# A hybrid decoder trunk: block 0's gather finished early, routing steps moved into the first expert job, and the loop over expert pairs partly written out

## The chip, the cores and the metric

The kernel runs on one core of one Trainium2 chip. The metric is the device time of one launch in microseconds (us). One core has TensorE (PE, matmuls, with its weight loads apart as PEld), VectorE (DVE), ScalarE (ACT), GpSimd (POOL), SyncE (SP, which here only issues DMAs) and DMA queues.

## The reference

A batch of one sequence, 256 tokens of width 1024, goes through two layers. Layer 0 is a gated recurrent block (RG-LRU) and a dense SwiGLU. Keys, values and forget gates are then projected once, and layer 1 is forgetting attention over them followed by a layer of experts:

```
logits = xn @ router                       # 256 x 8
top_v, top_i = top_k(logits, 2)            # the best two of eight experts
w = softmax(top_v)
for e in range(8):                         # expert SwiGLU, hidden width 3584
    y = y + gate[:, e] * (silu(xn @ w_gate[e]) * (xn @ w_up[e])) @ w_down[e]
```

A last RMSNorm follows. All is float32. The kernel computes an expert only for the tokens that chose it.

## The kernel before, in words

**Tiling.** Tokens are two blocks of 128. Every weight matrix is streamed as units of 1 MB (128 partitions x 2048 floats) through six raw buffers. ScalarE makes the high part of a unit (a rounded copy, line 699 in the expert stage, 429 before it), VectorE the low part (raw minus high, lines 1214 and 777), and TensorE multiplies three times per product (low x high, high x low, high x high; lines 1331 to 1333). SyncE loads unit u as soon as VectorE has finished the low part of unit u - 6.

**The expert stage.** The tokens of each expert are gathered into a job of up to 128. A job has 42 units of 12 matmuls each: gate and up projections in four column groups, and down projections. A second round of eight jobs, for experts with more than 128 tokens, is run only if it is needed; in this input it is not, so there are eight jobs, four pairs. The high and low parts run three units ahead of TensorE (MLEAD). Each engine runs a loop over all pairs but the last, and then the last pair written out (expert_pair(pair, True)); the number of pairs is read from SBUF by a value load (last_pair, which is 3 here). At the end of a job ScalarE copies its result from PSUM to y_sb (line 744) and stores it; near unit 38 the next job's tokens are transposed from tok, whose load ScalarE issues at unit 10 of each job.

**Routing.** For each block of tokens: x is completed by add_half, VectorE forms the mean square, GpSimd its power -0.5 (rstd3, line 365), ScalarE and TensorE make x's transpose and the router's logits (router_half), VectorE picks the best two (choose_two), TensorE counts ranks with a triangular matrix (rank_done, line 1664 for block 1), VectorE turns the rank into the selection matrix sel (first_expert, line 1151). The first expert's tokens are gathered by matmul: for each of eight chunks of 128 features and each block, two matmuls (low and high source) with sel as moving operand (source, lines 1653 and 1654). A bank of PSUM holds two chunks. A start flag on one chunk concerns the whole bank, so before the change a chunk is closed by block 1 before its neighbour is opened. The other experts' tokens go through HBM: GpSimd computes row numbers (13 small steps, lines 377 to 390) and scatters xs_g with four indirect DMAs (line 399); tok_sent counts them.

**The order around the change** is an order written out by hand, engine by engine. TensorE at the end of the routing:

```
for c in (0, 2, 4):
    source(c, 0)
keep_warm(1, 3)
router_half(1, 1)
keep_warm(3, 3)
pe.wait_ge(mask_ready, 2)
```

keep_warm(n) is n float32 matmuls 256 columns wide (two records each, line 1387) whose result is not used. VectorE: choose_two(1), offsets(1), source_lo(1), first_expert(1), counts, then tokens_lo (the low part of the gathered chunks, line 1206), the low parts of the second and third unit of the expert stage, last_slots, token_row(1), and the loop. ScalarE: source_hi(1), the high part of the third unit, tokens_hi (line 689), the exponentials of the gates, and the loop, whose body begins with an activation that loads the table for Silu.

## Time and profile before

| | us |
|---|---|
| median of 3 timed runs | 1405.22 (1404.57 to 1405.4) |
| the profiled execution | 1409.09 |
| its span | 1407.3 |
| TensorE busy | 1382.2 (98%) |
| VectorE busy | 1123.9 (80%) |
| ScalarE busy | 935.5 (66%) |
| GpSimd busy | 55.7 (4%) |
| TensorE's granted clock, mean | 0.996 of full |

The profile is of one execution. Starts and durations in its views are counted from the start of the span. "Idle before" is the time in which an engine stood still ahead of an instruction, with the instruction that released it; "issue" there means that nothing in the profile explains the wait. The expert stage begins at 440.79 us and takes the rest of the span. A matmul's record is longer than the spacing of two matmuls, since they overlap; the cost of one is read from the starts.

### The profile page before, as it was taken

What the parts mean: (1) busy time and instruction counts of PE and PEld (TensorE: products, weight loads), DVE (VectorE), ACT (ScalarE), POOL (GpSimd) and SP (SyncE); (2) the same over time, 40 slices, a digit from 0 to 9 for tenths busy, and PEclk for the clock granted to TensorE, in tenths of its full rate; (3) what the DMA queues carried; (4) which work ended last, traced back from release to release, by engine and by line L of the source; (5) the groups of instructions that cost most, each with busy time, mean ns of one, the idle gap of its engine ahead of it and who ended that gap; (6) DMA issues with size and microseconds to landing.
All of it is one profiled execution on the core that took longest, in us unless ns stands there. A gap on an engine that the chain in (4) does not pass through costs nothing.

```text
span 1407.3 us, 19750 instructions
## 1 busy us (share of the span) xinstructions
PE 1382.2 (98%) x7321; PEld 1182.9 (84%) x7321; DVE 1123.9 (80%) x875; ACT 935.5 (66%) x736; POOL 55.7 (4%) x88
## 2 busy tenths in 40 slices
PE   8989999999999999999999999999999999999997
PEld 7979999979888888888788888888888888888886
DVE  7885544576668898889798888888889888898996
ACT  5853344364656777777777777777777777777774
POOL 2002000002003000000000000000000000003000
PEclk9999999999999999999999999999999999999999
DMA  9447955659444999999999999999999999999992
GB/s 350 163 141 276 361 179 181 190 167 380 159 150 140 422 419 379 407 384 365 337 382 370 361 413 376 369 365 408 374 361 406 372 366 404 390 359 379 421 382 103
DMA packets 148060, 454.26 MB, mean 323 GB/s; under 512 B 7560, under 2 KB 50672, under 8 KB 133648
## 3 DMA queue, kind: packets, MB, share of 16 engines
q1 hardware_dynamic: 139648, 423.65, 80.0%
q0 software_dynamic: 6144, 22.12, 4.0%
q10 hardware_dynamic: 2192, 7.39, 1.3%
q8 instruction: 58, 0.95, 0.3%
q14 instruction: 18, 0.15, 0.0%
HBM read 429.54 MB, written 23.59 MB: 322 GB/s over the span
## 4 chain that ended last, share of the span: by engine, by line
PE 93%; DVE 4%; ACT 2%; issue 1%; DMA 0%; ACTq 0%; DVEq 0%; POOLq 0%; POOL 0%
PE bank L1331 30%; PE bank L1333 29%; PE bank L1332 29%; PE bank L1721 2%; DVE w_lo L777 1%; PE bank L1729 0%; PE bank L1598 0%; ACT w_hi L429 0%; PE bank L1574 0%; PE bank L1551 0%; DMA rows<-in_lru_lambda 0%; DVE rc L922 0%; DVE act_lo L799 0%; PE bank L1429 0%; PE bank L1626 0%
## 5 line engine op out<-in xcount | busy, mean ns | idle before, releaser
L1214 DVE TENSOR_TENSOR w_lo<-raw,w_hi 128x2048 fp32r<-128x2048 f32 x249 | 566.4, 2290 | 74.9 <-ACT w_hi L699 73.8
L699 ACT ACTIVATE w_hi<-raw 128x2048 fp32r<-128x2048 f32 x249 | 475.2, 1918 | 143.6 <-PE bank L1333 131.1
L1331 PE MATMUL bank<-w_hi,act_lo 128*128 128x512 f32 (+1 forms) x752 | 291.7, 388 | 5.2 <-issue 3.2
L1333 PE MATMUL bank<-w_hi,act_hi 128*128 128x512 f32 (+1 forms) x752 | 290.4, 386 | 0.0
L1332 PE MATMUL bank<-w_lo,act_hi 128*128 128x512 f32 (+1 forms) x752 | 289.8, 385 | 0.0
L777 DVE TENSOR_TENSOR w_lo<-raw,w_hi 128x2048 fp32r<-128x2048 f32 x67 | 153.2, 2290 | 95.5 <-ACT w_hi L429 95.2
L1214 DVE TENSOR_TENSOR alt_lo<-raw,alt_hi 128x2048 fp32r<-128x2048 f32 x84 | 192.4, 2290 | 35.9 <-ACT alt_hi L699 35.0
L699 ACT ACTIVATE alt_hi<-raw 128x2048 fp32r<-128x2048 f32 x84 | 161.0, 1917 | 43.5 <-PE bank L1333 38.3
L1331 PEld LDWEIGHTS bank<-w_hi,act_lo 128*128 128x128 f32 x752 | 141.8, 189 | 34.9 <-issue 5.1
L1331 PE MATMUL bank<-act_hi,w_lo 128*128 128x256 f32 x576 | 165.7, 288 | 1.9 <-DVE act_lo L789 1.9
L1333 PEld LDWEIGHTS bank<-w_hi,act_hi 128*128 128x128 f32 x752 | 141.6, 188 | 28.5
L1332 PEld LDWEIGHTS bank<-w_lo,act_hi 128*128 128x128 f32 x752 | 141.6, 188 | 27.9
L1332 PE MATMUL bank<-act_lo,w_hi 128*128 128x256 f32 x576 | 162.9, 283 | 0.0
L1333 PE MATMUL bank<-act_hi,w_hi 128*128 128x256 f32 x576 | 162.8, 283 | 0.0
L429 ACT ACTIVATE w_hi<-raw 128x2048 fp32r<-128x2048 f32 x67 | 128.0, 1912 | 38.0 <-PE bank L1333 38.0
L1331 PE MATMUL bank<-w_hi,hid_lo 128*128 128x512 f32 x376 | 147.7, 393 | 0.0
L1333 PE MATMUL bank<-w_hi,hid_hi 128*128 128x512 f32 x376 | 146.5, 390 | 0.0
L1332 PE MATMUL bank<-w_lo,hid_hi 128*128 128x512 f32 x376 | 146.4, 389 | 0.0
L1331 PEld LDWEIGHTS bank<-act_hi,w_lo 128*128 128x128 f32 x576 | 110.2, 191 | 6.6 <-issue 4.7
L1332 PEld LDWEIGHTS bank<-act_lo,w_hi 128*128 128x128 f32 x576 | 110.4, 192 | 0.4
L1333 PEld LDWEIGHTS bank<-act_hi,w_hi 128*128 128x128 f32 x576 | 110.3, 192 | 0.0
L1331 PE MATMUL bank<-alt_hi,act_lo 128*128 128x512 f32 x240 | 94.8, 395 | 0.8 <-DVE alt_lo L1214 0.8
(295 smaller groups left out, 1654.4 us busy)
## 6 DMA issues: line engine op xcount, KB each, us to landing
raw<-in_moe_w_gu SPq DMA_DIRECT2D x224, 1024.0 KB, 7.4
raw<-in_moe_w_down SPq DMA_DIRECT2D x112, 1024.0 KB, 7.7
raw<-in_mlp_w_gu SPq DMA_DIRECT2D x22, 1024.0 KB, 5.0
raw<-in_mlp_w_down SPq DMA_DIRECT2D x11, 1024.0 KB, 4.9
raw<-in_lru_w_in SPq DMA_DIRECT2D x8, 1024.0 KB, 11.0
tok_rows<-zeros POOLq DMA_DIRECT2D x16, 512.0 KB, 13.8
raw<-in_w_kvf SPq DMA_DIRECT2D x8, 1024.0 KB, 5.3
raw<-in_fox_w_qg SPq DMA_DIRECT2D x8, 1024.0 KB, 5.3
```

The costliest lines, as they stand in the source:

```text
L429: a.activation(w_hi[:, u % SPL, :], raw[:, u % RAW, :], ACT.Copy).then_inc(hi_done, 1)
L699: a.activation(moe_slot(g)[0], raw[:, u % RAW, :], ACT.Copy).then_inc(hi_done, 1)
L777: v.tensor_tensor(w_lo[:, u % SPL, :], raw[:, u % RAW, :], w_hi[:, u % SPL, :].bitcast(f32), ALU.subtract).then_inc(lo_done, 1)
L1214: v.tensor_tensor(lo, raw[:, u % RAW, :], hi.bitcast(f32), ALU.subtract).then_inc(lo_done, 1)
L1331: t_.matmul(dst, l_lo, r_hi, start=start, stop=False)
L1332: t_.matmul(dst, l_hi, r_lo, start=False, stop=False)
L1333: return t_.matmul(dst, l_hi, r_hi, start=False, stop=stop)
L1721: last = t_.transpose(banks2[3][:, n * P:(n + 1) * P], hid_rows[:, n // 2, n % 2, :], ident[:])
```

## The change

- The gather of block 0 is done for all eight chunks before block 1's mask is awaited: the first matmul of each bank is 256 columns wide, with sel in its first half and a blank (zero) matrix in its second, and so opens both chunks of the bank. Four chunks are opened ahead of the last router part, in the place of sel-only matmuls of three chunks and one keep_warm, and four behind it. Block 1 then adds its 16 matmuls.
- VectorE's source_lo(1) is cut into halves with first_expert(1) between them; the low part of the second expert unit is cut into halves, one ahead of choose_two(1), one behind the third and fourth gathered chunk.
- The ranks for the rows and last_slots move from ahead of the expert stage into the first job behind unit k = 2, token_row(1) behind k = 5; ScalarE's exponentials go to k = 1 and the Silu activation of the first pair to k = 2; the first job's token load goes from k = 10 to k = 20.
- The pairs: the first is written out, then a loop over the middle ones (one here), then the last two written out. Before, three were looped and one written out. The semaphores' counts are the same.

```diff
-TOK_LOAD_AT = 10
+TOK_LOAD_AT, FIRST_TOK_LOAD_AT = 10, 20
+FIRST_RANKS_AT, FIRST_ROWS_AT, FIRST_EXP_AT, FIRST_SILU_AT = 2, 5, 1, 2
...
-        last_pair = sb("last_pair", [P, 1], i32)
+        middle_pairs = sb("middle_pairs", [P, 1], i32)
...
-            sel = sb("sel", [P, NT, P], f32r, ffn)
+            sel = sb("sel", [P, NT + 1, P], f32r, ffn)
...
-            pair = pool.value_load(last_pair[0:1, 0:1], min_val=NE // 2 - 1, max_val=NE - 1)
-            pool.wait_ge(y_stored, 32 * pair + 17)
+            middle = pool.value_load(middle_pairs[0:1, 0:1], min_val=NE // 2 - 3, max_val=NE - 3)
+            pool.wait_ge(y_stored, 32 * (middle + 2) + 17)
...
+                first = isinstance(i, int)
+                if not first:
+                    a.activation(scrap[:], ident[:, 0:1], ACT.Silu)
...
-                        if k == TOK_LOAD_AT and not final_job:
+                        if k == (FIRST_TOK_LOAD_AT if first and b == 0 else TOK_LOAD_AT) and not final_job:
...
                         if not (final_job and k + MLEAD >= JU):
                             moe_hi(i, JU * b + k + MLEAD)
+                        if first and b == 0 and k == FIRST_EXP_AT:
+                            exponentials()
+                        if first and b == 0 and k == FIRST_SILU_AT:
+                            a.activation(scrap[:], ident[:, 0:1], ACT.Silu)
...
+            def exponentials():
+                act.wait_ge(v1_ready, 1)
+                for t in range(NT):
+                    a.activation(route[:, 5, t, :], route[:, 0, t, :], ACT.Exp, bias=rcol[:, 0, t:t + 1]).then_inc(e_ready, 1)
+
             act.wait_ge(njobs_ready, 1)
-            pair = act.value_load(last_pair[0:1, 0:1], min_val=NE // 2 - 1, max_val=NE - 1)
-            with act.Fori(0, pair) as i:
-                expert_pair(i, False)
-            expert_pair(pair, True)
+            middle = act.value_load(middle_pairs[0:1, 0:1], min_val=NE // 2 - 3, max_val=NE - 3)
+            expert_pair(0, False)
+            with act.Fori(0, middle) as i:
+                expert_pair(i + 1, False)
+            expert_pair(middle + 1, False)
+            expert_pair(middle + 2, True)
...
-            def source_lo(t):
+            def source_lo(t, part=slice(0, D)):
                 dve.wait_ge(xs_hi_done, t + 1)
-                v.scalar_tensor_tensor(out=src_lo[t], in0=x[:, t, :], scalar=rstd3[:, t:t + 1], in1=src_hi[t].bitcast(f32),
-                                       op0=ALU.mult, op1=ALU.subtract).then_inc(src_ready, 1)
+                v.scalar_tensor_tensor(out=src_lo[t][:, part], in0=x[:, t, part], scalar=rstd3[:, t:t + 1],
+                                       in1=src_hi[t][:, part].bitcast(f32), op0=ALU.mult, op1=ALU.subtract).then_inc(src_ready, 1)
...
-                v.tensor_scalar(sel[:, t, :], iota[:], slot0[:, t:t + 1], None, ALU.is_equal).then_inc(sel_built, 1)
+                v.tensor_scalar(sel[:, 2 * t, :], iota[:], slot0[:, t:t + 1], None, ALU.is_equal).then_inc(sel_built, 1)
...
+            def next_lo(part, last):
+                u = U_MOE + 1
+                dve.wait_ge(hi_done, u + 1)
+                ins = v.tensor_tensor(w_lo[:, u % SPL, part], raw[:, u % RAW, part], w_hi[:, u % SPL, part].bitcast(f32), ALU.subtract)
+                if last:
+                    ins.then_inc(lo_done, 1)
...
@@ -1169,26 +1188,30 @@
             choose_two(0)
             offsets(0)
             source_lo(0)
+            dve.wait_ge(rank_done, 1)
+            v.memset(sel[:, 1, :].bitcast(i32), 0).then_inc(sel_blank, 1)
             first_expert(0)
+            v.tensor_copy(route[:, EQ, 0, :], rank_ps[0])
             dve.wait_ge(unit_used, U_O + 4)
             add_half(1, 1)
             dve.wait_ge(x_added, 12)
             dve.wait_ge(sq3_dve, 2)
             square_part(1, slice(HALF, D), ms3[:, 0, 1:2], ms3[:, 1, 1:2])
+            next_lo(slice(0, UW // 2), False)
             choose_two(1)
             offsets(1)
-            source_lo(1)
+            source_lo(1, slice(0, HALF))
             first_expert(1)
-            v.tensor_copy(route[:, EQ, 0, :], rank_ps[0])
-            v.tensor_copy(route[:, EQ, 1, :], rank_ps[1])
+            source_lo(1, slice(HALF, D))
             dve.wait_ge(total_done, 1)
             link(v.tensor_reduce(njobs_f[:, 0:1], bank[3][:, 0:NE], AX.X, ALU.max))
             link(v.tensor_scalar(njobs_f[:, 1:2], njobs_f[:, 0:1], float(P), float(NE // 2), ALU.is_gt, ALU.mult))
-            v.tensor_scalar(last_pair[:], njobs_f[:, 1:2], float(NE // 2 - 1), None, ALU.add).then_inc(njobs_ready, 1)
-            v.tensor_scalar(rcol[:, 0, :], top8[:, :, 0], -1.0, None, ALU.mult).then_inc(v1_ready, 1)
-            for t in range(NT):
-                last = v.tensor_tensor_scan(prod[:, 0, t, :], ones[:, 0:NE], route[:, MASK, t, :], 0.0, ALU.mult, ALU.add)
-            last.then_inc(ranks_copied, 1)
+            v.tensor_scalar(middle_pairs[:], njobs_f[:, 1:2], float(NE // 2 - 3), None, ALU.add).then_inc(njobs_ready, 1)
+
+            def ranks_for_rows():
+                for t in range(NT):
+                    last = v.tensor_tensor_scan(prod[:, 0, t, :], ones[:, 0:NE], route[:, MASK, t, :], 0.0, ALU.mult, ALU.add)
+                last.then_inc(ranks_copied, 1)
 
...
                             moe_lo(i, JU * b + k + MLEAD)
+                        if first and b == 0 and k == FIRST_RANKS_AT:
+                            ranks_for_rows()
+                            last_slots()
+                        if first and b == 0 and k == FIRST_ROWS_AT:
+                            token_row(1)
...
-            tokens_lo(range(0, 4))
-            split_lo(U_MOE + 1)
+            tokens_lo(range(0, 2))
+            v.tensor_copy(route[:, EQ, 1, :], rank_ps[1])
+            v.tensor_scalar(rcol[:, 0, :], top8[:, :, 0], -1.0, None, ALU.mult).then_inc(v1_ready, 1)
+            tokens_lo(range(2, 4))
+            next_lo(slice(UW // 2, UW), True)
             tokens_lo(range(4, 8))
             split_lo(U_MOE + 2)
-            last_slots()
-            token_row(1)
-            pair = dve.value_load(last_pair[0:1, 0:1], min_val=NE // 2 - 1, max_val=NE - 1)
-            with dve.Fori(0, pair) as i:
-                expert_pair(i, False)
-            expert_pair(pair, True)
+            dve.wait_ge(njobs_ready, 1)
+            middle = dve.value_load(middle_pairs[0:1, 0:1], min_val=NE // 2 - 3, max_val=NE - 3)
+            expert_pair(0, False)
+            with dve.Fori(0, middle) as i:
+                expert_pair(i + 1, False)
+            expert_pair(middle + 1, False)
+            expert_pair(middle + 2, True)
...
-            def source(c, t):
-                dst = bank[4 + c // 2][:, (c % 2) * P:(c % 2 + 1) * P]
-                w = slice(c * P, (c + 1) * P)
-                t_.matmul(dst, src_lo[t][:, w], sel[:, t, :], start=t == 0, stop=False)
-                return t_.matmul(dst, src_hi[t][:, w], sel[:, t, :], start=False, stop=t == NT - 1)
+            def source(c, t, lo, start=False, stop=False):
+                wide = 2 * P if start else P
+                dst = bank[4 + c // 2][:, (c % 2) * P:(c % 2) * P + wide]
+                chosen = sel[:, 0:2, :].rearrange("p c n -> p (c n)") if start else sel[:, 2 * t, :]
+                return t_.matmul(dst, (src_lo if lo else src_hi)[t][:, c * P:(c + 1) * P], chosen, start=start, stop=stop)
+
+            def open_chunks(c):
+                source(c, 0, True, start=True)
+                source(c, 0, False)
+                source(c + 1, 0, True)
+                source(c + 1, 0, False)
 
             pe.wait_ge(src_ready, 1)
+            pe.wait_ge(sel_blank, 1)
             pe.wait_ge(sel_built, 1)
-            for c in (0, 2, 4):
-                source(c, 0)
-            keep_warm(1, 3)
+            open_chunks(0)
+            open_chunks(2)
             router_half(1, 1)
+            open_chunks(4)
+            open_chunks(6)
             keep_warm(3, 3)
             pe.wait_ge(mask_ready, 2)
             t_.matmul(bank[2][:, 0:NE], before[:], m1, start=False, stop=True).then_inc(rank_done, 1)
             t_.matmul(bank[3][:, 0:NE], ones[:, 0:P], m0, start=True, stop=False)
             t_.matmul(bank[3][:, 0:NE], ones[:, 0:P], m1, start=False, stop=True).then_inc(total_done, 1)
             keep_warm(2, 1)
-            pe.wait_ge(src_ready, 2)
             pe.wait_ge(sel_built, 2)
-            source(6, 0)
             for c in range(0, KD, 2):
-                source(c, 1)
-                source(c + 1, 0)
-                source(c + 1, 1).then_inc(gathered, 1)
+                pe.wait_ge(src_ready, 2 + c // 4)
+                source(c, 1, True)
+                source(c, 1, False)
+                source(c + 1, 1, True)
+                source(c + 1, 1, False, stop=True).then_inc(gathered, 1)
...
             pe.wait_ge(njobs_ready, 1)
-            pair = pe.value_load(last_pair[0:1, 0:1], min_val=NE // 2 - 1, max_val=NE - 1)
-            with pe.Fori(0, pair) as i:
-                expert_pair(i, False)
-            expert_pair(pair, True)
+            middle = pe.value_load(middle_pairs[0:1, 0:1], min_val=NE // 2 - 3, max_val=NE - 3)
+            expert_pair(0, False)
+            with pe.Fori(0, middle) as i:
+                expert_pair(i + 1, False)
+            expert_pair(middle + 1, False)
+            expert_pair(middle + 2, True)
```

## Rows read from the trace of the kernel before

**Rows 1.** The page: busy time of TensorE; the chain by engine

```profile
PE 1382.2 (98%) x7321; PEld 1182.9 (84%) x7321; DVE 1123.9 (80%) x875; ACT 935.5 (66%) x736; POOL 55.7 (4%) x88
...
PE 93%; DVE 4%; ACT 2%; issue 1%; DMA 0%; ACTq 0%; DVEq 0%; POOLq 0%; POOL 0%
```

**Rows 2.** Waits of TensorE, 455 to 1407 us (total, times, longest)

```profile
PE bank L1331 <- issue: 3.2, 2, 2.8
```

**Rows 3.** Timeline of TensorE, 433 to 451 us (start us, us, engine, line, operation, [idle before])

```profile
433.71 0.95 PE L1626 MATMUL bank<-rt_g,k_T 128*128 128x8 f32 x8
434.52 1.54 PE L1387 MATMUL bank<-ones 128*128 128x256 f32 x6
...
436.55 1.11 PE L1387 MATMUL bank<-ones 128*128 128x256 f32 x4
437.87 0.30 PE L1653 MATMUL bank<-sel,act_lo 128*128 128x128 f32 x1 [0.20 <-DVE sel L1151]
...
440.79 0.45 PE L1331 MATMUL bank<-w_hi,act_lo 128*128 128x512 f32 x1
...
446.43 0.50 PE L1331 MATMUL bank<-w_hi,act_lo 128*128 128x512 f32 x1
...
449.06 0.39 PE L1333 MATMUL bank<-w_hi,act_hi 128*128 128x512 f32 x1
450.29 0.50 PE L1331 MATMUL bank<-alt_hi,act_lo 128*128 128x512 f32 x1 [0.85 <-DVE alt_lo L1214]
```

**Rows 4.** Timeline of VectorE, 434 to 448 us

```profile
434.70 0.23 DVE L1138 TENSOR_SCALAR route<-bank,rstd 128x8 f32<-128x8 f32 x1 [1.85 <-PE bank L1626]
...
436.05 1.28 DVE L1132 SCALAR_TENSOR_TENSOR alt_lo<-x,rstd,alt_hi 128x1024 fp32r<-128x1024 f32 x1
...
437.43 0.29 DVE L1151 TENSOR_SCALAR sel<-iota,slot 128x128 fp32r<-128x128 f32 x1
...
439.64 1.28 DVE L1206 SCALAR_TENSOR_TENSOR act_lo<-bank,cols,act_hi 128x128 fp32r<-128x128 f32 x4 [1.10 <-ACT act_hi L689]
...
447.95 2.29 DVE L1214 TENSOR_TENSOR alt_lo<-raw,alt_hi 128x2048 fp32r<-128x2048 f32 x1
```

**Rows 5.** Timeline of ScalarE, the gathered chunks' copies

```profile
438.98 2.63 ACT L689 ACTIVATE act_hi<-bank,cols 128x128 fp32r<-128x128 f32 x8 [2.51 <-PE bank L1654]
```

**Rows 6.** Timelines of GpSimd and of VectorE beside it

```profile
432.94 0.55 POOL L365 TENSOR_TENSOR rstd<-ms,neghalf 128x1 f32<-128x1 f32 x1 [8.06 <-DVE ms L1088]
...
1287.29 1.76 POOL L405 TENSOR_TENSOR zeros<-neghalf 128x2 f32<-128x2 f32 x1 [829.61 <-DMA y_rows<-y_sb]
...
1286.71 2.28 DVE L1214 TENSOR_TENSOR alt_lo<-raw,alt_hi 128x2048 fp32r<-128x2048 f32 x1
```

**Rows 7.** Timelines of ScalarE at five of seven job ends

```profile
561.30 1.03 ACT L744 ACTIVATE y_sb<-bank 128x1024 f32<-128x1024 f32 x1 [0.94 <-PE bank L1333]
...
679.97 1.02 ACT L744 ACTIVATE y_sb<-bank 128x1024 f32<-128x1024 f32 x1 [0.93 <-PE bank L1333]
...
803.33 1.03 ACT L744 ACTIVATE y_sb<-bank 128x1024 f32<-128x1024 f32 x1 [0.94 <-PE bank L1333]
...
922.00 1.03 ACT L744 ACTIVATE y_sb<-bank 128x1024 f32<-128x1024 f32 x1 [0.94 <-PE bank L1333]
...
1160.01 1.03 ACT L744 ACTIVATE y_sb<-bank 128x1024 f32<-128x1024 f32 x1 [0.94 <-PE bank L1333]
```

**Rows 8.** TensorE at both jumps; busy time (count) by engine, clock, DMA share, GB/s

```profile
682.57 0.49 PE L1331 MATMUL bank<-w_hi,act_lo 128*128 128x512 f32 x1 [2.77 <-issue]
...
684.00:686.00 2.00, 2.00 (x6) 1.61 (x5) 0.72 (x1) 1.25 (x1) 0.00 (x0) 0.50 0.94 360
...
922.21 0.49 PE L1331 MATMUL bank<-w_hi,act_lo 128*128 128x512 f32 x1 [0.38 <-issue]
```

**Rows 9.** GpSimd's last scatter; the page's DMA rate in 40 slices

```profile
455.78 1.90 POOL L399 DMA_INDIRECT tok_rows<-xs_g,row_i  x1 [0.30 <-issue]
...
GB/s 350 163 141 276 361 179 181 190 167 380 159 150 140 422 419 379 407 384 365 337 382 370 361 413 376 369 365 408 374 361 406 372 366 404 390 359 379 421 382 103
```

More of the change, by code:

```diff
@@ L211, in yoco_kernel @@
         sq3_dve, rstd3_ready, xT_done, xT_copied, total_done, ranks_copied, pool_link = (sem(n) for n in ("sq3_dve", "rstd3_ready", "xT_done", "xT_copied", "total_done", "ranks_copied", "pool_link"))
-        sel_built, gathered, tok_hi_done, tok_lo_done = (sem(n) for n in ("sel_built", "gathered", "tok_hi_done", "tok_lo_done"))
+        sel_built, sel_blank, gathered, tok_hi_done, tok_lo_done = (sem(n) for n in ("sel_built", "sel_blank", "gathered", "tok_hi_done", "tok_lo_done"))
         zeros_ready, tok_blank, y_blank, gmoe_loaded, xsg_ready, rows_ready, tok_sent = (sem(n) for n in ("zeros_ready", "tok_blank", "y_blank", "gmoe_loaded", "xsg_ready", "rows_ready", "tok_sent"))
@@ L305, in _ @@
             sp.wait_ge(njobs_ready, 1)
-            pair = sp.value_load(last_pair[0:1, 0:1], min_val=NE // 2 - 1, max_val=NE - 1)
-            with sp.If(pair > NE // 2 - 1):
+            middle = sp.value_load(middle_pairs[0:1, 0:1], min_val=NE // 2 - 3, max_val=NE - 3)
+            with sp.If(middle > NE // 2 - 3):
                 with sp.Fori(NE, 2 * NE) as j:
@@ L715, in expert_pair @@
             def expert_pair(i, final):
-                a.activation(scrap[:], ident[:, 0:1], ACT.Silu)
+                first = isinstance(i, int)
+                if not first:
+                    a.activation(scrap[:], ident[:, 0:1], ACT.Silu)
                 for b in range(2):
@@ L749, in _ @@
             tokens_hi()
-            act.wait_ge(v1_ready, 1)
-            for t in range(NT):
-                a.activation(route[:, 5, t, :], route[:, 0, t, :], ACT.Exp, bias=rcol[:, 0, t:t + 1]).then_inc(e_ready, 1)
+            def exponentials():
+                act.wait_ge(v1_ready, 1)
+                for t in range(NT):
+                    a.activation(route[:, 5, t, :], route[:, 0, t, :], ACT.Exp, bias=rcol[:, 0, t:t + 1]).then_inc(e_ready, 1)
             act.wait_ge(njobs_ready, 1)
-            pair = act.value_load(last_pair[0:1, 0:1], min_val=NE // 2 - 1, max_val=NE - 1)
-            with act.Fori(0, pair) as i:
-                expert_pair(i, False)
-            expert_pair(pair, True)
+            middle = act.value_load(middle_pairs[0:1, 0:1], min_val=NE // 2 - 3, max_val=NE - 3)
[4 more added lines that the diff above has]
+            expert_pair(middle + 2, True)
             for n, (t, half) in enumerate(((0, 0), (1, 0), (0, 1))):
@@ L1186, in _ @@
             link(v.tensor_scalar(njobs_f[:, 1:2], njobs_f[:, 0:1], float(P), float(NE // 2), ALU.is_gt, ALU.mult))
-            v.tensor_scalar(last_pair[:], njobs_f[:, 1:2], float(NE // 2 - 1), None, ALU.add).then_inc(njobs_ready, 1)
-            v.tensor_scalar(rcol[:, 0, :], top8[:, :, 0], -1.0, None, ALU.mult).then_inc(v1_ready, 1)
-            for t in range(NT):
-                last = v.tensor_tensor_scan(prod[:, 0, t, :], ones[:, 0:NE], route[:, MASK, t, :], 0.0, ALU.mult, ALU.add)
-            last.then_inc(ranks_copied, 1)
+            v.tensor_scalar(middle_pairs[:], njobs_f[:, 1:2], float(NE // 2 - 3), None, ALU.add).then_inc(njobs_ready, 1)
[3 more added lines that the diff above has]
+                last.then_inc(ranks_copied, 1)
             def last_slots():
@@ L1230, in expert_pair @@
             def expert_pair(i, final):
+                first = isinstance(i, int)
                 for b in range(2):
```

## The prediction

> **What bounds the kernel now.** I read the page first. TensorE is busy 98% of the span and carries 93% of the chain of waits [rows 1]; no other engine sets the end. So only two things can move the time: TensorE work that goes, and holes in TensorE's stream that close. Next I read TensorE's waits behind 455 us, the expert stage after its start: the whole list is one line, two holes put down to "issue", 3.2 us together [rows 2]. Everything else that this change can touch lies where the routing ends, between 430 and 451 us, so there I read the timelines engine by engine.
>
> TensorE at the end of the routing [rows 3]: warming matmuls at 436.55, the first gather matmul at 437.87, the first expert matmul at 440.79. Between the last two lie 26 gather matmuls, (440.79 - 437.87) / 26 = 0.112 us each. Then come two late starts. Units are 12 matmuls at 0.227 us, 2.73 us a unit. The matmul at 449.06 should be followed at 449.29; it is followed at 450.29, and the one after a stop has 0.11 more, so 1.11 us; the row names VectorE's low half of the fourth unit. At 446.43 the hole is about 0.19 (0.09 before it, 0.10 behind it). Together 1.30 us.
>
> The job boundaries: ScalarE copies each job's result out (y_sb) once per job, so its starts are a ruler [rows 7]. 561.30 to 679.97 is 118.67 us, 803.33 to 922.00 is 118.67, 922.00 to 1160.01 is 238.01 for two jobs, but 679.97 to 803.33 is 123.36. The loop of the kernel jumps back twice, at about 680 and 922. The first jump costs 123.36 - 118.67 = 4.69 us, the second 238.01 - 2 x 118.67 = 0.67. The loop's exit near 1160 lies in no long interval: 118.67 x 2 + 0.67 is used up. What the 4.69 is made of [rows 8]: TensorE idle 2.77 us before 682.57 for "issue", and then a granted clock of 0.50, the lower level of 1.2 GHz, in 684 to 686, with 6 matmuls in 2 us where 9 fit. At 922.21 the idle time is 0.38 and no clock falls.
>
> The Trainium skill, "Runtime: NRT & Kernel Launch", section "Instruction fetch mechanics", says that instructions are prefetched only in sequence and a taken branch out of the window stalls for a fetch. By that rule a loop run once has no stall at all and both terms above go; by the rows alone one could also hold that the first hole is a chance of this execution. The 2.77 us row agrees with the rule, the 0.38 row only weakly.
>
> **The change part by part.** (1) Block 0's gather is finished for all eight chunks before block 1's. Behind sel of block 1 stood 26 gather matmuls; now 16 do: 10 x 0.112 = 1.12 us less behind that point. But TensorE works in order, and the ten have to stand somewhere. Two go ahead of the last router part (433.71) in the place of one keep_warm (two matmuls, 0.46 us); eight go behind it, ahead of keep_warm(3), whose six matmuls run from 434.52 at (1.54 - 0.39) / 5 = 0.23 us each. The 0.39 is the last record's length, taken from 449.06's. Today that block ends at 434.52 + 6 x 0.23 = 435.9, just when VectorE's mask of block 1 is there (five small steps from 434.70 and source_lo behind them at 436.05 [rows 4]), so that it hides wholly; rank and counts follow, (436.55 - 435.9) = 0.65 us, then keep_warm(2), 4 x 0.24 to 437.5, and VectorE's sel at 437.43 + 0.29 releases the gather at 437.87. Nothing is taken out of the second stretch. So: router part from about 433.7, chunks 4 to 7 from 434.5 for 8 x 0.112 = 0.9, plus up to 0.2 for the two matmuls that are 256 columns wide (0.112 for 128 columns and 0.227 for 512 bound them): 435.5. Warming to 436.9, ranks and counts to 437.55, warming to 438.5. Block 1's rank is 1.0 us later than today. The gather starts at 438.5 for 437.87: 0.63 us later. I take the records' spacing here, and keep 0.3 us each way.
>
> (2) source_lo of block 1 is cut in two with sel between. The whole is 1.28 us from 436.05 [rows 4], half is 0.65, so VectorE could give sel at 437.15; but the rank comes at about 437.15, and sel at 437.65. It is still ahead of 438.5: the cut buys nothing on the path, and the second half (to 438.3) is in time for chunk 4.
>
> (3) From there: the first chunk pair is ready with its fourth matmul, 438.5 + 0.34 + 0.28 = 439.1. Today ScalarE copies at 438.98 [rows 5] and VectorE follows at 439.64 [rows 4], 0.66 later; so VectorE at 439.8, two chunks at 0.31, TensorE can begin at 440.45. Its gather ends at 438.5 + 16 x 0.112 = 440.3. The load of the number of pairs waits for three counts of VectorE, some 0.5 us behind source_lo's second half, by 438.9. First expert matmul 440.45 for 440.79: **0.34 us**, of the 1.12 that the count of matmuls promises.
>
> (4) The second unit's low half, 2.29 us behind the first four chunks, is done half in VectorE's idle time (1.85 us before 434.70 [rows 4]) and half behind chunk 3. VectorE now: chunks 0 and 1 to 440.4, two small ones, chunks 2 and 3 to 441.15, half a unit (1.12) to 442.3, four chunks (1.1) to 443.4, third unit (2.2) to 445.6. TensorE wants the third at 440.45 + 5.46 = 445.9: 0.3 us of slack. last_slots and token_row(1), which run just ahead of 447.95 today, are gone from there, so the fourth unit is ready at 447.8 where TensorE wants it at 448.6. Both late starts vanish: **1.30 us**. ScalarE keeps up: its fourth unit's high half starts when eight copies at 2.63 / 8 us [rows 5] are done, at 439.1 + 2.65 = 441.8.
>
> (5) What is moved into the first job: on VectorE ranks and slots (about 0.7 us) at k = 2 and token_row (as large as source_lo, 1.28) at k = 5; on ScalarE two exponentials (0.5) at k = 1 and the table load (1.28 and 0.2) at k = 2. VectorE needs 2.2 us a unit against 2.73 of TensorE, so it gains 0.5 a unit: its slack is 0.8 us at unit 3, 1.3 at unit 4 and 1.8 at unit 5; less 0.7 and plus 0.5 it is 1.6 at unit 6, and where token_row lands it has grown to some 2.6 and 1.3 is left. ScalarE (unit 5 by 447.8, table load by 449.3) has unit 6 ready by 451.2, VectorE by 455.1, and TensorE wants it at 440.45 + 6 x 2.73 = 456.8. No stall: 0. The memset (0 to 0.29, the price of sel itself) and the copied ranks (some 0.15) beside first_expert(0) lie ahead of block 1's mask, which now may come 0.9 us later than at present before TensorE asks for it. That cover hides them: 0.
>
> (6) The token rows' scatter is 2 MB in four indirect DMAs, today the last of them at 455.78 [rows 9]. It now comes behind 460, when the weights are six units ahead rather than while they are catching up; at about 420 GB/s [rows 9] it takes 5 us of transfer against some 8 us of lead, and the first token load waits until k = 20 instead of 10. I take 0; bounds 0 to 3 us (lead lost altogether).
>
> (7) First and last two pairs are written out, one pair stays in the loop, run once: no backward jump in this input's case. **4.69 + 0.67 = 5.36 us**. The entry into the loop falls into the middle of the stream; today's entry is covered by the gather and shows nothing, between 0 and the 0.67 of a cheap jump; I take 0, as for the exit. ScalarE's table load at the loop's head remains, and today's second jump shows that it stalls nobody.
>
> Sum: 0.34 + 1.30 + 5.36 = **7.0 us**. The profiled execution took 1409.09 us (span 1407.3 and 1.8 around it), so it would be 1402.1. The median of the timed runs is 1405.22, 3.9 less than the profiled one; taking the same off it gives 1398.2 us. What this measurement can tell from no change is about 0.2%, 2.8 us.
>
> **The rivals.**
> A. *The first jump's stall belongs to the profiled execution.* For it: 3.9 us is close to 4.69 - 0.67 = 4.0, the two jumps are alike in code and unlike in price, and the timed runs agree within 0.8 us. Against it: an execution with a profile is often somewhat longer for other reasons. Then the gain is 0.34 + 1.30 + 2 x 0.67 = 3.0 us: 1402.2.
> B. *GpSimd's power for block 1 gets stuck behind the moved half unit.* At 1287.29 a two-element tensor_tensor took 1.76 us [rows 6], ending just when VectorE's alt_lo, 2.28 us from 1286.71, ended. The power that gives rstd of block 1 runs at 432.94 for 0.55, exactly where the new 1.12 us subtract starts. It would then end at about 434.6; the router's logits come then too, ScalarE's src_hi(1) ends at 435.8, and VectorE uses it at 436.05. Hidden, and even 0.9 us more would be, since TensorE asks for the mask at 436.9. Only if the half unit starts late as well does it cost, 0.5 to 1.1: 7.0 - 1.1 = 5.9, 1399.3.
> The Trainium skill, "GPSIMD Engine Reference", section "Key points", speaks against the change here: GpSimd shares its SBUF interfaces with VectorE and contends with instructions that have two SBUF inputs. The 1.76 us row agrees; by the rule the power waits, and by the sum above the wait is paid by nobody.
> C. *Slower: the row chain starves.* The same hold (the 1.76 us row) meets GpSimd's 13 small steps and four scatters, which move from 438 to 451 and later, under VectorE's back-to-back subtracts. If each step waits for one 2.75 us unit, rows are ready at 452 + 36 = 488; four scatters at 4.7 end at 507 and land by 510. ScalarE stands at k = 20 (440.45 + 54.6 + 0.95 = 496) in front of all later high halves; about 3.8 us of that is slack. Stall 10 us, net +3 us: 1408.2, and 1412 if the scatters are slower by as much again. It decides from a landing at about 507 on. Against it: VectorE idles 0.5 us in each unit, which lets two or three steps through, and today's scatters ran in 1.9 us each under full VectorE [rows 9].
> D. *The loop still costs.* Exit or entry pays like today's first jump: gain 7.0 - 4.7 = 2.3, 1402.9.
>
> **How the numbers follow.** Forecast 1398.2 with 0.52; A 0.20; B 0.08; C 0.06; D 0.08; and 0.06 that the front brings the whole 1.1 us or a little more, 1397.0. The forecast's own range is 1396.8 to 1400. The whole range, 1396.2 to 1402.6, takes in B and A and leaves C and part of D outside. Faster means under 1402.4: the forecast, B, the last case, half of A and a third of D: 0.80. Within 0.2%: 0.15. Slower: 0.05.
>
> **What would show it.** In the changed profile: the rank matmuls of block 1 at about 436.9 for 435.9, its first gather at 438.5 and the first expert matmul at 440.45; no wait for alt_lo near 447; y_sb intervals of 118.7 us everywhere, no "issue" idle of TensorE and no granted clock under 1; rstd(1) ending by 434.6; the token load's issue at about 496. I am wrong if any y_sb interval stays above 119.5, if TensorE idles before unit 2 or 3, or if the timed median falls by 4 us while the profiled one falls by 8.

## The result and the profile after

The changed kernel took 1402.86 us in the median of 20 timed runs (1401.22 to 1404.3), the kernel before 1405.34 us in 20 runs beside it (1404.57 to 1409.22). The ratio is 0.998, with a 95% interval of 0.9973 to 0.9987. Forecast were 1398.2 us and a range of 1396.2 to 1402.6. The direction was right, the size was not: 2.5 us came where 7.0 were forecast. A second set (e1 below) has 1402.16 against 1405.69, ratio 0.997 (0.9958 to 0.9982). Both sets of the changed kernel together have a median of 1402.47 in 29 runs, about 3 us under the kernel before.

The two profiled executions shown first differ by much more, 1407.3 to 1399.5 us of span, and this is the point of the case. Page and waits of the kernel after:

```profile
span 1399.5 us, 19511 instructions
PE 1377.9 (98%) x7319; PEld 1180.8 (84%) x7319; DVE 1124.0 (80%) x878; ACT 933.8 (67%) x734; POOL 66.6 (5%) x88
...
PE 94%; DVE 3%; ACT 1%; issue 1%; DMA 0%; ACTq 0%; DVEq 0%; POOLq 0%; POOL 0%
```

TensorE has no wait left in the list behind 430 us, where [rows 2] had two. Its timeline at the end of the routing (start, us, engine, line, operation), against [rows 3]:

```profile
432.96 1.05 PE L1659 MATMUL bank<-rt_g,k_T 128*128 128x8 f32 x8
433.87 0.36 PE L1687 MATMUL bank<-sel,act_lo 128*128 128x256 f32 x1
...
434.81 1.51 PE L1420 MATMUL bank<-ones 128*128 128x256 f32 x6
436.16 0.28 PE L1705 MATMUL bank<-route,before 128*128 128x8 f32 x2
...
437.50 0.41 PE L1687 MATMUL bank<-sel,alt_lo 128*128 128x128 f32 x1
...
439.61 0.50 PE L1364 MATMUL bank<-w_hi,act_lo 128*128 128x512 f32 x1
```

Absolute times can't be compared between executions, since the start of the kernel varies (see the table below). I count from one place that all kernels share, the matmul that ends a wait of TensorE of 1.70 us in the recurrent layer: 75.12 us in the profile of before, 74.63 after. From there the first expert matmul comes at 365.67 before (440.79 - 75.12) and 364.98 after: 0.69 us earlier, while block 1's rank comes 0.75 later (436.16 - 74.63 = 361.53 for 435.90 - 75.12 = 360.78). Both late starts of [rows 3] are gone; the matmuls from 439.94 on stand 0.23 apart.

The ruler of [rows 7], ScalarE's copies at the job ends (timelines of ScalarE of the kernel after):

```profile
558.63 1.03 ACT L751 ACTIVATE y_sb<-bank 128x1024 f32<-128x1024 f32 x1 [0.74 <-PE bank L1366]
...
677.30 1.03 ACT L751 ACTIVATE y_sb<-bank 128x1024 f32<-128x1024 f32 x1 [0.74 <-PE bank L1366]
...
796.11 1.03 ACT L751 ACTIVATE y_sb<-bank 128x1024 f32<-128x1024 f32 x1 [0.94 <-PE bank L1366]
...
914.79 1.03 ACT L751 ACTIVATE y_sb<-bank 128x1024 f32<-128x1024 f32 x1 [0.94 <-PE bank L1366]
```

The intervals are 118.67, 118.81 and 118.68 us, and the three behind them 118.67, 118.67 and 118.68. The loop is entered in the second, for 0.14 us, and no jump is left.

GpSimd's power for block 1 and the token rows (timeline of GpSimd, after), against [rows 6] and [rows 9]:

```profile
432.44 1.46 POOL L366 TENSOR_TENSOR rstd<-ms,neghalf 128x1 f32<-128x1 f32 x1 [8.06 <-DVE ms L1100]
451.45 0.49 POOL L379 TENSOR_SCALAR pick<-prod 128x16 f32<-128x16 f32 x2 [17.55 <-DVE prod L1213]
451.91 2.27 POOL L380 TENSOR_SCALAR route<-route 128x16 f32<-128x16 f32 x1
...
475.32 0.95 POOL L400 DMA_INDIRECT tok_rows<-xs_g,row_i  x1 [0.30 <-issue]
```

The power took 1.46 us instead of 0.55, and the last scatter is issued 19.5 us later than before (475.32 for 455.78). The moved half unit of VectorE runs at that moment (timeline of VectorE, after), and the router's use comes just behind:

```profile
432.27 1.22 DVE L1179 TENSOR_TENSOR w_lo<-raw,w_hi 128x1024 fp32r<-128x1024 f32 x1
434.05 0.23 DVE L1150 TENSOR_SCALAR route<-bank,rstd 128x8 f32<-128x8 f32 x1 [0.56 <-PE bank L1659]
```

VectorE waits there for TensorE's logits, not for the power, which ends at 433.90.

### The profile page after: what moved, and what is told of

The parts are those of the page before. It is cut to its first block, busy times and chain, and to the rows that moved or that the text cites. A ratio compares the mean times of both kernels' runs of the same rounds, so it can differ in the third digit from the quotient of the medians.

```text
span 1399.5 us, 19511 instructions
## 1 busy us (share of the span) xinstructions
PE 1377.9 (98%) x7319; PEld 1180.8 (84%) x7319; DVE 1124.0 (80%) x878; ACT 933.8 (67%) x734; POOL 66.6 (5%) x88
## 4 chain that ended last, share of the span: by engine, by line
PE 94%; DVE 3%; ACT 1%; issue 1%; DMA 0%; ACTq 0%; DVEq 0%; POOLq 0%; POOL 0%
PE bank L1364 30%; PE bank L1366 30%; PE bank L1365 30%; PE bank L1762 2%; DVE w_lo L789 1%; PE bank L1770 0%; PE bank L1631 0%; ACT w_hi L430 0%; PE bank L1607 0%; DMA rows<-in_lru_lambda 0%; PE bank L1584 0%; DVE rc L934 0%; DVE act_lo L811 0%; PE bank L1687 0%; PE bank L1462 0%
## 6 DMA issues: line engine op xcount, KB each, us to landing
tok_rows<-zeros POOLq DMA_DIRECT2D x16, 512.0 KB, 14.2
```

## The experiments

My theory after the result: the profiled execution of before was an untypical one (1409.09 us, of twenty timed runs only one was slower), its first jump cost 4.69 us where a typical one costs under 1, and the changed kernel's profiled execution (1401.22 us) was the fastest of its twenty. The rival: the change is worth 7 us and the timed comparison hides it.

Two numbers per profile carry the argument: A, from the common matmul near 75 us to the first y_sb copy (all that lies ahead of the jumps), and B, from there to the end of the span. All are worked out from the profiles named.

| kernel | common matmul | A | B |
|---|---|---|---|
| before, first profile | 75.12 | 486.18 | 846.0 |
| before, e2 | 75.51 | 486.21 | 842.3 |
| loops only, e3 | 75.84 | 486.19 | 840.8 |
| after | 74.63 | 484.00 | 840.9 |
| after, e1 | 76.91 | 484.01 | 840.8 |
| one jump, e4 | 75.46 | 484.00 | 844.1 |
| one jump, e8 | 75.52 | 484.07 | 849.6 |
| steps back, e5 | 75.03 | 498.04 | 840.8 |
| keep_warm 1, e6 | 76.01 | 483.19 | 840.8 |
| keep_warm 1, e12 | 75.39 | 483.14 | 840.8 |
| whole unit, e7 | 76.70 | 484.72 | 840.8 |
| before, 40 small matmuls more, e9 | 90.94 | 486.34 | 843.0 |
| one jump, 16 small matmuls more, e10 | 77.26 | 485.69 | 842.9 |
| one jump, 40 small matmuls more, e11 | 87.13 | 483.97 | 842.0 |

A repeats within 0.2 us from execution to execution of the same front, but for e10, where a fallen clock explains it (see there). B repeats within 0.1 us where nothing jumps back. What varies is the start and the jump.

**e1, the changed kernel again; e2, the kernel before again.** No edit.

> The changed kernel once more, unchanged, for the profile of another execution and for more timed runs. Theory 1 (the first jump's 4.69 us belonged to the one profiled execution of before, and the changed kernel's own profiled execution at 1401.2 was the lowest of its twenty): the time is 1402.9 within 0.5, and a typical profile holds 1 to 3 us of idle or half-clock time that the first profile did not have, in the expert stage. Rival (the change gains 7 us and the comparison of twenty was spoilt by chance): the median falls to 1401 or under.

> The kernel before once more, for the profile of another execution. Theory 1: the time is 1405.3, the profiled span is near 1403.5, and the first backward jump, near 682 us, costs 0.5 to 1.5 us and is followed by no half clock. Rival (the jump always costs 4.7): the span is 1407 again and the interval between the second and third y_sb copy is 123.4 us.

Measured: e1 1402.16 us, e2 1405.71. In e2's profile (span 1404.0) the rows at the two jumps are

```profile
680.59 0.49 PE L1331 MATMUL bank<-w_hi,act_lo 128*128 128x512 f32 x1 [0.37 <-issue]
...
918.92 0.49 PE L1331 MATMUL bank<-w_hi,act_lo 128*128 128x512 f32 x1 [0.70 <-issue]
```

and ScalarE's copies around the first of them, which [rows 7] had 123.36 apart, are 119.33 apart (timeline of ScalarE, e2):

```profile
680.39 1.02 ACT L744 ACTIVATE y_sb<-bank 128x1024 f32<-128x1024 f32 x1 [0.94 <-PE bank L1333]
...
799.72 1.03 ACT L744 ACTIVATE y_sb<-bank 128x1024 f32<-128x1024 f32 x1 [0.94 <-PE bank L1333]
```

The jumps cost 0.66 and 0.99 us here and no clock falls. The idle time of 2.77 us and the stretch at a granted clock of 0.50 [rows 8] are not in this execution. Of e2's twelve timed runs three took 1409.6 to 1409.8 us, 4 more than its median, so the dear jump seems to be a thing of some executions (only the first profile shows it in one of them). All sets together fit this: of 111 timed runs of the kernel before, 18 lie above 1408 us, up to 1411.5, and of the changed kernel's 29 none above 1404.3. So the rival falls. One expectation missed too: e1 was to show 1 to 3 us of idle or half-clock time in the expert stage; it has none (the clock falls only in the last 10 us of the span, as in every profile here). Its span is 2.2 us longer than the first profile's because everything from the common matmul on is 2.3 us later: the spread comes from the start.

**e3, the loops alone.** Before, with the pairs written out as in the change (the same on VectorE and ScalarE):

```diff
-            with pe.Fori(0, pair) as i:
-                expert_pair(i, False)
-            expert_pair(pair, True)
+            expert_pair(0, False)
+            with pe.Fori(0, middle) as i:
+                expert_pair(i + 1, False)
+            expert_pair(middle + 1, False)
+            expert_pair(middle + 2, True)
```

> Before, with only the pairs written out as in the change (first, one in the loop, last two). Theory 1: two cheap jumps go, 1.3 us: ratio 0.9991, 1404.0. Rival (jumps cost 5.36 in every execution): 1400. A third way (the written-out code costs something of its own, by instruction fetch): not faster than 1405.3.

Measured 1404.49 us, ratio to the kernel before 0.9989 (0.998 to 0.9998), as the theory has it; B falls from 842.3 to 840.8. The written-out code has no price that B shows. The rest of the gain, 2.2 us of A, is the front's.

**e4 and e8, one jump left.** The changed kernel, with two pairs in the loop and only the last written out behind it:

```diff
             with pe.Fori(0, middle) as i:
                 expert_pair(i + 1, False)
-            expert_pair(middle + 1, False)
-            expert_pair(middle + 2, True)
+            expert_pair(middle + 1, True)
```

> The changed kernel, but with two pairs in the loop and only the last written out behind it: one backward jump instead of none. Theory 1: 0.7 us slower than the changed kernel, 1403.5; the profile has one idle time for issue of TensorE at the jump, 0.4 to 2.8 us. If the writing-out costs something, it is as fast as the changed kernel or faster.

> The kernel with one backward jump once more, for the profile of a typical execution (its median was 1411.1 and the profile kept was of one at 1405.4, with a hole of 3.0 us at the jump). If the jump alone is responsible, the interval between the fourth and fifth y_sb is 127 to 128 us in an execution of 1411, and all other intervals are 118.7. Rival: other places lose time too, by the written-out code.

Measured 1411.14 and 1410.81 us: a single jump made the kernel 8.5 us slower than the changed one, and slower than before with two jumps. The theory's 0.7 us was far off. e4's profile caught an execution at 1405.39. TensorE goes past its jump there with 0.07 us lost (915.05 to 915.35, for 0.23) and stands still for 2.84 us four matmuls behind it, ahead of 919.37; with what the restart costs, the interval is 3.3 us longer than the usual 118.67. So the hole that e8's expectation places at the jump was not at the jump. e8's profile is of an execution at 1410.94. There the interval with the jump is 1043.19 - 915.74 = 127.45 us, and no other is long. Timeline of TensorE, e8:

```profile
915.18 0.39 PE L1364 MATMUL bank<-alt_hi,act_hi 128*128 128x512 f32 x1
916.44 0.49 PE L1362 MATMUL bank<-w_hi,act_lo 128*128 128x512 f32 x1 [0.87 <-issue]
...
917.23 0.40 PE L1362 MATMUL bank<-w_hi,act_lo 128*128 128x512 f32 x1
923.29 0.80 PE L1363 MATMUL bank<-w_lo,act_hi 128*128 128x512 f32 x1 [5.67 <-issue]
```

and the stretch behind it (busy time and count of PE, PEld, DVE, ACT, POOL, then granted clock, DMA share, GB/s):

```profile
923.00:925.00 2.00, 1.71 (x4) 1.42 (x5) 0.00 (x0) 0.00 (x0) 0.00 (x0) 0.50 0.85 317
```

Two holes, one at the jump and a larger one ahead of the same matmul as in e4, and then 1.2 GHz until 926.87. Nothing that another engine gives is waited for. All other intervals are as in the changed kernel, so the written-out code loses no time elsewhere.

**e9 to e11, the same jumps in another place of the instruction stream.** Only matmuls of two columns are added, at the very start:

```diff
             keep_warm(4, 6)
+            for _ in range(40):      # 16 in e10
+                t_.matmul(bank[6][:, 0:2], ones[:, 0:P], ones[:, 0:2], start=True, stop=True)
```

> The kernel before with 40 matmuls of two columns more behind the first warming matmuls, where TensorE waits for data; they only shift TensorE's later instructions in its stream, the order is the same, and they may cost 1 to 5 us at the start. Read from the profile: the two intervals of y_sb with a backward jump. Theory (what a jump costs hangs on where its target lies in the stretches in which instructions are fetched): they differ from 119.3 and 119.7 by more than 1 us. Rival (a jump costs 0.7 to 1 us here wherever it lies): 119.2 to 119.8 both.

> The kernel with one backward jump, with 16 matmuls of two columns more at the start. Its interval with the jump was 121.98 and 127.45 us in two profiles, with a second hole four matmuls behind the first. Theory of the place: the second hole moves to other instructions or vanishes. Rival (the pair written out ahead makes the loop's jump dear by itself): 127.4 again, holes at the same two matmuls.

> The same with 40 such matmuls. Theory of the place: another interval again, between 119.3 and 128, and the holes in another place than with 16. Rival: 127.4 and the same two matmuls.

Measured: e9 1421.87 us, e10 1405.69, e11 1417.58. e9 and e11 contain the price of 40 matmuls at the start, where they turned out dear (the common matmul is at 90.94 and 87.13 us), so the totals say nothing; the intervals of y_sb with a jump do. e9: 119.7 and 119.95, against 119.33 and 119.66 in e2: the expectation that they move by over 1 us missed. In the one-jump kernel the interval went from 127.45 (121.98 in e4) to 120.69 with 16 matmuls and 119.85 with 40, and the hole four matmuls behind the jump is gone in both. Both have one hole left, at the jump itself; e11 was expected to have it elsewhere than e10, and that missed. The view names VectorE for e10's (timeline of TensorE, e10):

```profile
920.66 0.49 PE L1362 MATMUL bank<-w_hi,act_lo 128*128 128x512 f32 x1 [1.73 <-DVE w_lo L1236]
```

I don't believe the name. VectorE's low half ends at 920.49 there, 1.38 us behind the start of the y_sb copy; it ends 1.38 us behind it in e4, e8 and e11 too, and there TensorE starts the same matmul before that end. It is the low part of a unit that TensorE needs much later, so this hole is the jump's as well.

e10's total of 1405.69 us against e8's 1410.81, with 16 matmuls more, says the same in timed runs. e10 and e11 ran on another chip than e4 and e8, and the one-jump kernel without added matmuls did not run there. Against the chip as the cause: e4 and e8 ran on two chips and agree, and the kernel before took 1405.69, 1405.9 and 1405.79 us on the three. So the price of one and the same jump, between the same instructions, hangs on where it stands in the stream. Which place is dear, and by what rule, three positions don't show, and the kernel before, moved by 40, changed its prices by under 0.4 us. The Trainium skill, "Runtime: NRT & Kernel Launch", section "Instruction fetch mechanics", gives a mechanism of this kind, prefetch in fixed blocks that a taken branch breaks; the runs of the one-jump kernel agree with it and don't prove it, since no row here shows the fetch.

One more thing stands in e10's profile. Its A is 485.69 us, 1.7 above the changed kernel's, whose front it shares. The granted clock fell at the end of the routing, though TensorE was not idle there (the stretch, as above, then the warming matmuls, which take 1.51 us in the changed kernel's profile):

```profile
438.00:440.00 2.00, 2.00 (x7) 1.64 (x7) 0.78 (x2) 1.54 (x1) 0.00 (x0) 0.50 0.01 4
```

```profile
438.09 2.54 PE L1418 MATMUL bank<-ones 128*128 128x256 f32 x6
```

So the front can lose 1.7 us to the clock in some executions, with all its warming matmuls in place. The profiles of the changed kernel itself don't show it.

**e5, the small steps back ahead of the expert stage.** In the changed kernel:

```diff
             split_lo(U_MOE + 2)
+            ranks_for_rows()
+            last_slots()
+            token_row(1)
...
-                        if k == (FIRST_TOK_LOAD_AT if first and b == 0 else TOK_LOAD_AT) and not final_job:
+                        if k == TOK_LOAD_AT and not final_job:
```

The exponentials and the Silu activation also stand ahead of the first pair again; the copy of block 1's ranks ahead of them waits for its own end, some 0.1 us. This is not quite the order of the kernel before, which computes the ranks for GpSimd ahead of tokens_lo (at 438.30): here they stand behind the third unit's low half, at 445.13.

> The changed kernel with the small routing steps back ahead of the expert stage: ranks, last_slots and token_row(1) on VectorE behind the third unit's low half, exponentials and the Silu activation on ScalarE ahead of the first pair, the first token load at k = 10 again. In the two profiles of the changed kernel the first y_sb comes 484.0 us after the first late start of the recurrent layer (the matmul near 75 us), in three profiles without the front 486.2. Theory: the late starts at the second and fourth unit come back, 1.1 to 1.3 of the 2.2 us; 485.2, ratio to the changed kernel 1.0009. Rival (the gain is the gather's alone): 484.0.

Measured 1417.93 us, ratio to the kernel before 1.0076 (1.006 to 1.0092), and 1.011 to the changed kernel's 1402.47: both theories missed. The late start at the fourth unit is back (1.03 us), but far more is lost near 480: a hole of 10.89 us ahead of 488.78 and 1.6 us by the fallen clock behind it. Waits of e5, 460 to 500 us (total, times, longest), and its GpSimd in the same job:

```profile
ACT w_hi L700 <- DMA tok_rows<-xs_g,row_i: 16.5, 1, 16.5
DVE w_lo L1235 <- ACT w_hi L700: 16.0, 1, 16.0
PEld bank L1360 <- DVE w_lo L1235: 11.3, 1, 11.3
PE bank L1360 <- DVE w_lo L1235: 10.9, 1, 10.9
```

```profile
445.46 0.49 POOL L379 TENSOR_SCALAR pick<-prod 128x16 f32<-128x16 f32 x2 [11.07 <-DVE prod L1211]
...
449.42 4.38 POOL L383 TENSOR_TENSOR pick<-pick,route 128x16 f32<-128x16 f32 x2
453.76 2.27 POOL L384 TENSOR_TENSOR route<-route 128x16 f32<-128x16 f32 x1
...
472.86 0.95 POOL L400 DMA_INDIRECT tok_rows<-xs_g,row_i  x1 [0.30 <-issue]
```

This is rival C of the prediction, caught in the act. The ranks reach GpSimd at 445.46, when VectorE is already busy without a pause; eight of GpSimd's 13 small steps then last about as long as a subtract of VectorE, 2.2 us each, and the chain takes 20.1 us (445.46 to 465.55) where the kernel before needed 5.1 (438.64 to 443.74), since there it ran beside a VectorE that was mostly idle. The last scatter is issued at 472.86 and seen by ScalarE at 484.0. ScalarE stands at k = 10 for 16.5 us with all later high halves behind it. In the changed kernel the chain starts later still (451.45) and takes 16.0 us, its last scatter is issued at 475.32, and the token load asks for it at 492.72. With the same 11 us from issue to landing that leaves some 6 us. e5 moved the steps and the token load together, and no run has the steps in the first job with the load at k = 10. An estimate from these rows: ten units of 2.73 us earlier the load would ask at 465.4 and wait to 486.5, longer than in e5, where the wait made A 14 us longer (498.04 for 484.00). So the move of the token load to k = 20 is most likely what keeps the other moves from costing as much.

**e6 and e12, less warming.**

```diff
-            keep_warm(3, 3)
+            keep_warm(1, 3)
```

> The changed kernel with keep_warm(1, 3) for keep_warm(3, 3) ahead of block 1's rank, so four float32 matmuls of 256 columns fewer. Theory: the eight gather matmuls that now stand ahead of it have taken the place that VectorE's mask left, so the warming matmuls are on the path: the rank comes 0.9 us earlier, the gather 0.65 to 0.9, and the first y_sb stands at 483.2 after the anchor near 75 us; 1402.4 becomes 1401.7. Rival 1 (sel is held by VectorE): no change. Rival 2 (the clock falls for want of work): slower by over 1 us, with a granted clock under 1 near 440.

> The changed kernel with keep_warm(1, 3) once more. Its first y_sb came 0.8 us earlier than the changed kernel's in the profile, but six of its twelve timed runs took 1404 to 1408. Theory (it is 0.8 us faster and the slow half was chance): median 1401.5 to 1402. Rival (with less warming the clock falls in some executions, or another stall arises): again a second group above 1404, and if the profile kept is one of them, it shows a granted clock under 1 or a hole of over 2 us.

Measured 1403.13 and 1402.08 us. A is 483.19 and 483.14, 0.8 us under the changed kernel, as worked out: the warming matmuls are on the path, now that the gather of block 0 has taken the time in which VectorE makes the mask. But the timed runs don't show it: 24 runs have a median of 1402.16 against 1402.47 of the changed kernel, and 10 of the 24 lie at 1404 or above, up to 1407.8, where the changed kernel's slowest of 29 is 1404.3. Both profiles that were kept are of executions near 1401 us and show neither a hole nor a half clock between 430 and 1390 us. The clocks say more. In the six of the 24 above 1406 us the granted clock has a mean of 0.993 or 0.994, in those under 1403 of 0.996 to 0.998, and in all 29 of the changed kernel of 0.997 to 0.999. By an estimate, 0.004 of 1405 us is 5.6 us of work at full clock, about what those six are longer. So those six spent more time at 1.2 GHz, as the rivals of e6 and e12 have it. Where in the kernel they did is not known, as no profile of one was kept, and e10 shows a fall at this place with the full warming. Four of the changed kernel's 29 lie above 1404 too. Whether less warming brings such times stays open, and so I don't call this kernel better.

**e7, the half unit whole again.**

```diff
-            next_lo(slice(0, UW // 2), False)
             choose_two(1)
...
-            next_lo(slice(UW // 2, UW), True)
+            split_lo(U_MOE + 1)
```

> The changed kernel with the second unit's low half whole behind the fourth gathered chunk, as before. Theory: it is ready 1.1 us later, at 442.4 for 441.3, which TensorE wants near 442.3, and the third unit at 445.6 for 444.6, wanted at 445.1: a late start of about 0.5 us, paid once; GpSimd's power for block 1 takes 0.55 instead of 1.46 us, and the gather begins no sooner. First y_sb at 484.5 from the anchor. Rival (the power's wait costs more than the half unit gives): 484.0 or under.

Measured 1402.97 us, and A 484.72, 0.72 us over the changed kernel. One late start with an idle time is in its timeline (TensorE), at the third unit, 0.39 us by the starts, and GpSimd's power is short again:

```profile
447.88 0.47 PE L1363 MATMUL bank<-w_hi,act_lo 128*128 128x512 f32 x1 [0.23 <-DVE w_lo L789]
```

```profile
434.53 0.54 POOL L366 TENSOR_TENSOR rstd<-ms,neghalf 128x1 f32<-128x1 f32 x1 [8.06 <-DVE ms L1100]
```

The first gather matmul of block 1 comes 362.90 us behind the common matmul, for 362.87 in the changed kernel. So splitting the unit is worth 0.7 us of A, and its side effect on GpSimd costs nothing. The timed medians, 1402.97 and 1402.47, are too close to show it.

## Why the prediction missed

- **The backward jumps, term (7), 5.36 us: the step that failed.** Its mechanism was right (the jumps are gone, e3 alone gains), its size was not. It took both jumps from one execution. In a typical one they cost 0.66 + 0.99 us, and entering the loop now costs 0.14: 1.5 us, which is what B shows (842.3 to 840.8). The first jump's 4.69, with its hole of 2.77 us and the fallen clock, belongs to that execution. The prediction's rival A said so, priced it at 1402.2, and got a chance of 0.20 where the two facts it named (3.9 us between profile and median against 4.0 between the jumps, and timed runs within 0.8 us) should have made it the forecast. "An execution with a profile is often somewhat longer for other reasons" was not taken from any row, and the later ones don't bear it out: in every profiled execution here the reported time is the span plus 1.7 to 1.8 us, and those of e2 and e3 lie amid their timed runs. The step from the profiled execution to the median, "taking the same off", was the same error: most of these 3.9 us were the dear jump, which the change was to remove and the median did not hold. The prediction's own last sign of being wrong, the timed median falling by 4 us while the profiled time falls by 8, came in kind: 2.5 and 7.9 (1409.09 to 1401.22).
- **The range** ended at 1402.6 and the median is 1402.86. It held A's price but hardly anything behind it. D's price, 1402.9, is the measured median almost exactly, and that is chance: D's costly entry or exit is not there.
- **The front, 0.34 + 1.30 us.** A fell by 2.2 us, so this term was 0.5 too small. From the first expert matmul to the first y_sb it took 119.02 us for 120.51, 1.49 less for the 1.30 forecast; both late starts are gone. The first expert matmul came 0.69 earlier for 0.34 forecast: TensorE's last router part started 0.26 us earlier than today's (358.33 for 358.59 from the common matmul), and its steps were as long as I took them or a little shorter. Block 1's rank was 0.75 later for 1.0 forecast, its gather 0.12 later for 0.63. That the count of matmuls (1.12 us) would not be had in full, because the chunks stand in front of the warming block, was right; e6 shows the remainder on the path.
- **The half unit and rival B.** GpSimd's power was held, to 433.90, and was hidden behind the logits. It took 1.46 us beside the half unit and 0.54 without it (e7). The Trainium skill, "GPSIMD Engine Reference", section "Key points", says that GpSimd shares its SBUF interfaces with VectorE and contends with its instructions that have two SBUF inputs; these rows agree.
- **Steps in the first job, (5).** No stall of TensorE in two profiles: right.
- **Scatter and row chain, (6) and rival C.** 0 in the changed kernel was right. The mechanism of C was real and stronger in e5 than the 0.06 it was given suggests: in the changed kernel it stops some 6 us short of costing anything. Part of that margin was counted too high: the token load is issued at 492.72, where the prediction had about 496.
- **D, entry and exit.** 0.14 us for the entry, nothing for the exit.
- **What is left open.** A and B together give 2.2 + 1.5 = 3.7 us; the timed medians give 2.5 and 3.5. The means of all timed runs, 1406.2 us in 111 and 1402.8 in 29, are 3.5 apart; they take in the dear executions, too. The start of the kernel, where the common matmul lies between 74.6 and 76.9 us in the kernels without added work, is more than wide enough to hide the difference. Whether the changed kernel starts later on average is not known from two profiles.

## What to carry to other kernels

Before a gap in a profile becomes a term of a sum, hold the profiled execution's time against the timed runs: if it lies above them by about the size of the gap, the gap is probably that execution's own. Count from a common instruction, not from the start, when two executions are compared. When a step that feeds a slow engine is moved to where its neighbour is busy, move its consumer as well: by the estimate at e5, the moved token load was worth more than everything that it made room for. And where a view names an engine as what a wait ended on, look at the same place in a run without the wait before you believe it.

## What the runs showed of the hardware

- One backward jump of a loop whose body is two expert jobs cost between 0.7 and 8.8 us, depending on the execution and on where it stands in the instruction stream: 0.66 to 0.99 in e2, 4.69 in the first profile, 1.0 and 1.3 in e9, 3.3 and 8.8 in e4 and e8, and 2.0 and 1.2 with 16 and 40 small matmuls more ahead of it (120.69 and 119.85 for 118.67). Falling out of the loop cost nothing.
- After TensorE had stood still for 2.77, 5.67 and 10.89 us, the granted clock fell to 0.50 (1.2 GHz) shortly before or behind the restart, and 1.6 to 1.7 us were lost by it. After the idle times of 0.37 to 1.73 us at the other jumps, and after the one of 2.84 us in e4, no matmul spacing at the lower clock followed. In e10 it fell to 0.50 near 437 us without any idle time ahead of it, and 1.7 us were lost.
- Small GpSimd steps beside VectorE's subtracts of two SBUF operands mostly lasted about as long as the subtract, 2.2 us for 0.2: eight of the 13 in e5.
- 40 matmuls of two columns at the start took 14.2 us in e11 and 17.1 in e9, 0.35 to 0.43 apiece, and moved all later work by 12 to 15 us, where 1 to 5 were expected. The 16 of e10 took 3.7 us, 0.23 apiece. Why is not shown.
